# Router stage that prepares the first expert's high parts and rows, tanh moved into the mixing stage, and spacers ahead of matmul operands

## The chip, the core and the metric

The kernel runs on one core of a Trainium2 chip. Its engines work side by side and meet only at semaphores: TensorE (PE; its weight loads are PEld), VectorE (DVE), ScalarE (ACT), GpSimd (POOL) and SyncE (SP, which here issues DMAs). The metric is the device time of one execution in microseconds; less is better. Before the change the median of 3 runs is 1152.47 us (1152.2 to 1153.06).

## What is computed

One layer of a hybrid decoder, in float32, for 1024 prompt tokens and 64 sample tokens (1088 in all): an input projection, differential attention and a state-space scan, then the two stages with which the change deals, the output projection with its layer norm and the mixture of experts:

```python
mix = jnp.concatenate([a, s], axis=-1) @ lp['w_out']
x = layer_norm(DN_ALPHA * x + mix, lp['ln1_g'], lp['ln1_b'])
x = layer_norm(DN_ALPHA * x + moe(x, router_w, router_bias, w_gate, w_up, w_down), lp['ln2_g'], lp['ln2_b'])

def moe(x, ...):                       # 16 experts in 4 groups, top-2 inside one group
    scores = sigmoid(x2 @ router_w)    # route: group choice, top-2, weights normalised
    for e in range(N_EXPERTS):
        h = silu(x2 @ w_gate[e]) * (x2 @ w_up[e])
        out = out + gates[:, e:e + 1] * (h @ w_down[e])
```

## The kernel before

The program is a row of stages, each with a barrier over all engines behind it (L1264 and L1593 are lines of that kind in the profile). In their order: input projection and scan, attention, mixing, router, experts.

**Split products.** A float32 operand is split in a high part (rounded to float32r by a copy on ScalarE) and a low part (the difference, on VectorE). A product is three matmuls: high by high, high by low, low by high. Each matmul loads a 128x128 block of one operand and streams 512 columns of the other.

**Mixing stage** (`mix`, L1258). For 9 blocks of 128 tokens (the last has 64), `project_half` makes two halves of 512 columns with 24 matmuls each (L1387 to L1389): ap is loaded, wo0 and wo1 (high and low part of w_out) are streamed. Behind each half come either the 8 transposes of the normed rows (L1402) or the 16 small matmuls of the router's logits (L1412). VectorE makes the layer norm, ScalarE its square root (L1573), the copies of the transposes (L1582) and `keep_logits` (L1568), which copies the logits from PSUM to s.lgt. The gate and up weights of expert 0 are loaded to s.raw in this stage.

**Router stage** (`route`, L1590). ScalarE makes tanh of all logits (L1629, preceded by a table load), VectorE the sigmoid from it (L1689), and then a long chain of short operations in which nearly each waits for the one before (`ch(...)`). TensorE counts tokens (L1650, L1651) and later places them in blocks of 128 slots (L1657, semaphore placed). VectorE then writes the row numbers (s.held, L1755), on which GpSimd starts the gathers of the rows of blocks 0 and 1 (L1637, L1640, tile xg), and goes on with the tables that the experts' loops read: s.order, s.split_by, s.wtab, s.more_pairs (L1757 to L1786).

**Expert stage** (`experts`, L1799). It runs 25 blocks of 128 slots, sorted by expert. Of each block TensorE makes gate and up (psG, psU; 24 matmuls each), turns the next block's rows (psX, L1945), makes the down product of the block before (psY, 2 x 12 matmuls), and turns its own h (psH, L1977). ScalarE makes the high parts of the weights in quarters of a piece (`high`, L2015), VectorE the low parts (`low`, L2113). Rows go through `keep_x` (high, L2021) and `low_x` (low, L2118). Ahead of block 0 TensorE turns its rows, ScalarE runs high(0, 0), keep_x(0, 0), load_down(0) and high(0, 1), and VectorE low(0, 0), low_x(0, 0) and low(0, 1), in this order. Block 0's gate product waits for low_x and for the first quarter of low.

**Where operands lie.** Buffers are stacked from the left end of a partition in the order of the code, those marked right from the right end, each rounded up to 32 bytes. As the program before places them, whi, wlo, exs and ehs of the expert stage begin at 32 modulo 128 bytes, wi and xT of the input projection also at 32, ap of the mixing stage at 32, and wo0 and wo1 at 64. xg, on the right, begins at 0 modulo 128.

Of the kernel before, what the change touches and what calls it, by code (L numbers as in the profile page):

```python
# [1257 lines left out]
def mix(nc, io, s):  # L1258
# [5 lines left out]
    with ExitStack() as c:  # L1264
        sb = lambda n, sh, dt=F32: c.enter_context(nc.sbuf_tensor(n, sh, dt))
        sem = semaphores(nc, c)
        wo = [sb(f"wo{k}", [P, KD, D], F32R) for k in range(2)]
        wr = sb("wr", [P, KD, E])
# [39 lines left out]
        with nc.Block() as block:  # L1308
# [205 lines left out]
            def _(act):  # L1514
# [72 lines left out]
WIDE = (NSB + 2) // 2 * 2  # L1587


def route(nc, io, s):  # L1590


    with ExitStack() as c:  # L1593
# [15 lines left out]
        past = sb("past", [1, NSB + 1, E])  # L1609
# [12 lines left out]
        (seq, tanhed, ones_set, m_ready, counted, holds_ready, same_ready, placed, held_ready, idx_ready) = (  # L1622
            sem("ro_" + n) for n in "seq tanhed ones m_ready counted holds same placed held idx".split())
        parts = [slice(a, a + 6) for a in range(0, 2 * NBLK, 6)]

        with nc.Block() as block:
            @block.scalar
            def _(act):
                nc.scalar.activation(sc[:, :, :], s.lgt[:, :, :], ACT.Tanh, scale=0.5).then_inc(tanhed, 1)  # L1629
# [15 lines left out]
            def _(pe):  # L1645
# [14 lines left out]
                last.then_inc(placed, 1)  # L1660

            @block.vector
            def _(dve):
# [17 lines left out]
                nc.vector.memset(keep[:, :, :], 1.0)  # L1681
# [24 lines left out]
                tt(A(gate), A(gate), wide(ws[:, :], E), ALU.mult)  # L1706
                dve.wait_ge(counted, 1)
# [50 lines left out]
                ch(nc.vector.tensor_reduce(top[:, :], ne[:, :], AX.X, ALU.add))  # L1758
                ch(nc.vector.tensor_tensor_scan(w0[:, 0:E], ones[0:1, 0:E], ne[:, :], 0.0, ALU.mult, ALU.add))
                tt(s.slot_gate[:, :], s.slot_gate[:, :], held[:, 2, 0:NSB + 1], ALU.add)  # L1760
                ch(ts(w0[:, 0:E], w0[:, 0:E], ne[:, 0:1], None, ALU.subtract))
                ts(s.slot_gate[:, :], s.slot_gate[:, :], 1.0 / ALPHA, None, ALU.mult)
                among = past[:, 0:E, :]
                ch(tt(among, wide(count[0:1, 0:E], E), mid(w0[:, 0:E], E), ALU.is_gt))
                ch(nc.vector.tensor_reduce(eb[:, 0:E], among, AX.X, ALU.add))
                ts(s.order[:, :], eb[:, 0:E], E - 1.0, None, ALU.min)
                ch(ts(w0[:, 0:1], top[:, :], 1.0, None, ALU.add))
                ch(ts(eb[:, 0:E], count[0:1, 0:E], ne[:, 0:1], w0[:, 0:1], ALU.add, ALU.min))
                ch(ts(s.split_by[:, :], eb[:, 0:E], 4.0, None, ALU.mult))
# [586 lines left out]
```

## Time and profile before

| | before |
|---|---|
| median of 3 runs | 1152.47 us |
| the profiled execution | 1155.57 us |
| its span | 1153.52 us |
| TensorE busy | 1032.1 us (89%) |
| VectorE busy | 687.0 us (60%) |
| ScalarE busy | 526.9 us (46%) |
| GpSimd busy | 233.2 us (20%) |
| mean granted clock of TensorE | 0.944 |

A busy TensorE is not one at its peak: its matmuls overlap, so the pace is read from the distance of their starts and not from the duration that a row gives. The granted clock is the share of 2.4 GHz at which it may run; 0.50 is 1.2 GHz. Shares of the whole span say little here, since each stage has a limit of its own.

### The profile page before, as it was taken

Reading aid. Unit: us, or ns where it says so; the run is one execution under the profiler, and the core shown is the slowest. Engines: PE = TensorE matmul, PEld = TensorE weight load, DVE = VectorE, ACT = ScalarE, POOL = GpSimd, SP = SyncE. Lnnn points to the kernel's source line nnn. Section 1 sums busy time; section 2 is a strip of 40 time slices with the busy share of each in tenths; the row PEclk is TensorE's granted clock in tenths of the full one; section 3 lists DMA queues with packets and bytes.
Section 4 is the critical chain, followed back from the end, with each engine's and each line's share of the span. In section 5 each row is a group of like instructions: output and inputs, shape, how many; then the busy total and the mean of one; then the engine's idle time right before and its main releaser. Section 6 shows DMA issues by size and latency. Waiting matters only on the chain. (4 is left out here: it accounts for less than half of the span.)

```text
span 1153.5 us, 17852 instructions
## 1 busy us (share of the span) xinstructions
PE 1032.1 (89%) x5490; PEld 848.7 (74%) x5491; DVE 687.0 (60%) x1360; ACT 526.9 (46%) x902; POOL 233.2 (20%) x552
## 2 busy tenths in 40 slices
PE   7999999998799998999982599999999999999920
PEld 5887879888476786688862478888888888878810
DVE  4547367341689625466646566446666699676538
ACT  4232333433588735422210355444565688466434
POOL 0624455900200000000000112312222222132110
PEclk9998999999799999999995699999999999999965
DMA  7130241212750153733320766678769899988455
GB/s 244 54 109 19 70 121 44 73 38 66 276 176 2 45 164 110 299 110 110 110 83 18 309 223 211 186 242 287 250 222 311 282 330 382 367 296 271 126 143 203
DMA packets 52258, 201.34 MB, mean 175 GB/s; under 512 B 10115, under 2 KB 16131, under 8 KB 46051
## 3 DMA queue, kind: packets, MB, share of 16 engines
q1 hardware_dynamic: 41682, 138.43, 33.9%
q0 software_dynamic: 7488, 27.27, 10.0%
q10 hardware_dynamic: 3024, 34.87, 7.8%
q8 instruction: 32, 0.52, 0.2%
q14 instruction: 32, 0.25, 0.1%
HBM read 163.80 MB, written 36.73 MB: 174 GB/s over the span
## 5 line engine op out<-in xcount | busy, mean ns | idle before, releaser
L2113 DVE TENSOR_TENSOR wlo<-raw,whi 128x1024 fp32r<-128x1024 f32 x192 | 221.8, 1220 | 39.0 <-ACT whi L2015 38.8
L2015 ACT ACTIVATE whi<-raw 128x1024 fp32r<-128x1024 f32 x192 | 187.0, 1049 | 65.2 <-issue 32.7
L1956 PE MATMUL psG<-whi,exs 128*128 128x512 f32 x200 | 81.8, 409 | 8.8 <-DVE exs L2118 8.8
L1956 PE MATMUL psY<-whi,ehs 128*128 128x512 f32 x200 | 80.9, 404 | 4.1 <-DVE wlo L2113 4.1
L1958 PE MATMUL psG<-whi,exs 128*128 128x512 f32 x200 | 79.2, 396 | 0.0
L1957 PE MATMUL psG<-wlo,exs 128*128 128x512 f32 x200 | 79.0, 395 | 0.0
L1921 POOL DMA_INDIRECT acc<-eyb,idxs x25 | 40.9, 1634 | 187.5 <-ACT eyb L2033 187.5
L1958 PE MATMUL psY<-whi,ehs 128*128 128x512 f32 x200 | 78.7, 394 | 0.0
L1957 PE MATMUL psY<-wlo,ehs 128*128 128x512 f32 x200 | 78.5, 393 | 0.0
L1958 PE MATMUL psU<-whi,exs 128*128 128x512 f32 x200 | 78.1, 390 | 0.0
L1956 PE MATMUL psU<-whi,exs 128*128 128x512 f32 x200 | 77.8, 389 | 0.0
L1957 PE MATMUL psU<-wlo,exs 128*128 128x512 f32 x200 | 77.8, 389 | 0.0
L204 DVE CUSTOM_DVE_ANT_0 S<-psS,bias 128x128 f32<-128x128 f32 (+7 forms) x64 | 45.9, 755 | 37.9 <-DMA bias<-in_c_bias 29.6
L777 PE MATMUL pa<-xT,wi 128*128 128x288 f32 (+1 forms) x192 | 64.8, 337 | 1.1 <-DVE wi L955 1.1
L779 PE MATMUL pa<-xT,wi 128*128 128x288 f32 (+1 forms) x192 | 63.5, 331 | 0.0
L778 PE MATMUL pa<-xT,wi 128*128 128x288 f32 (+1 forms) x192 | 63.5, 331 | 0.0
L2021 ACT ACTIVATE exs<-psX 128x1024 fp32r<-128x1024 f32 x26 | 26.7, 1027 | 77.8 <-PE psX L1945 75.2
L777 PE MATMUL pa<-wi,xT 128*128 128x512 f32 (+1 forms) x144 | 58.8, 408 | 1.8 <-DVE wi L955 1.8
L1387 PE MATMUL pm<-wo,ap 128*128 128x512 f32 (+1 forms) x144 | 58.1, 403 | 0.7 <-ACT tg L1545 0.7
L778 PE MATMUL pa<-wi,xT 128*128 128x512 f32 (+1 forms) x144 | 57.2, 397 | 0.0
L779 PE MATMUL pa<-wi,xT 128*128 128x512 f32 (+1 forms) x144 | 57.2, 397 | 0.0
L1389 PE MATMUL pm<-wo,ap 128*128 128x512 f32 (+1 forms) x144 | 56.9, 395 | 0.0
(396 smaller groups left out, 2332.9 us busy)
## 6 DMA issues: line engine op xcount, KB each, us to landing
raw<-in_moe_w_gate SPq DMA_DIRECT2D x16, 2048.0 KB, 9.5
raw<-in_moe_w_up SPq DMA_DIRECT2D x16, 2048.0 KB, 9.7
raw<-in_moe_w_down ACTq DMA_DIRECT2D x16, 2048.0 KB, 8.4
w_raw<-in_w_in SPq DMA_DIRECT2D x27, 256.0 KB, 3.5
stg<-in_x_prompt SPq DMA_DIRECT2D x8, 512.0 KB, 4.3
kc<-in_cache_k SPq DMA_DIRECT2D x16, 256.0 KB, 2.9
vc<-in_cache_v SPq DMA_DIRECT2D x16, 256.0 KB, 3.2
mr<-in_w_out SPq DMA_DIRECT2D x8, 512.0 KB, 3.3
```

Of the source, the lines that this page charges most:

```text
L204: nc.vector.tensor_tensor_reduce(S[n % 2][j][:, 0:nk], psS[j][:, 0:nk], bias[:, h, (QB - 1 - i) * P:], -1.0, -NEG, ALU.add, ALU.min, nm[:, ...
L777: pe.matmul(out, *ops(0, 0), start=(k == 0), stop=False)
L778: pe.matmul(out, *ops(0, 1), start=False, stop=False)
L779: last = pe.matmul(out, *ops(1, 0), start=False, stop=(k == KD - 1))
L1387: pe.matmul(out, hi, wo[0][:, k, cols], start=(k == 0), stop=False)
L1389: last = pe.matmul(out, lo, wo[0][:, k, cols], start=False, stop=(k == KD - 1))
L1921: nc.gpsimd.indirect_dma_start(s.acc, bass.IndirectOffsetOnAxis(ap=idxs[:, 0:1], axis=0), yb[j][:, :], None, compute_op=ALU.add).then_inc( ...
L1956: pe.matmul(out, hi, w_hi, start=(k == 0), stop=False)
L1957: pe.matmul(out, hi, w_lo, start=False, stop=False)
L1958: last = pe.matmul(out, lo, w_hi, start=False, stop=(k == steps - 1))
L2015: nc.scalar.activation(whi[:, at], s.raw[:, at], ACT.Copy).then_inc(hi_made[i], 1)
L2113: nc.vector.tensor_tensor(wlo[:, at], s.raw[:, at], whi[:, at].bitcast(F32), ALU.subtract) \
```

## The change

- Spacers: 24 floats (96 bytes) ahead of wo and 8 floats (32 bytes) behind it in the mixing stage, 24 floats on the right below xg.
- `keep_logits` makes tanh instead of a copy for the last two blocks; for the first seven, one tanh over their 112 columns runs in the last turn of ScalarE's loop. The router's own tanh is gone, and the memsets that stood ahead of it move behind the gates.
- In the router ScalarE makes the eight quarters of whi for gate and up of expert 0; TensorE turns the rows of block 0 once they are gathered, and ScalarE copies them to x_hi. whi, that row buffer, psX and two semaphores are allocated outside the router for this. If the first expert is not expert 0, the expert stage makes whi again.
- In the expert stage the first turn_x, high(0, 0), keep_x(0, 0) and high(0, 1) are gone, and low_x(0, 0) goes ahead of low(0, 0).
- The router's tables are computed in another order: the comparison with `end` uses `far`, a number that is large for empty experts, so that a multiplication over 1 x 592 elements is gone, and it stands ahead of the wait for placed.

```diff
@@ mix @@
+        sb("mix_pad0", [P, 24])
         wo = [sb(f"wo{k}", [P, KD, D], F32R) for k in range(2)]
+        sb("mix_pad1", [P, 8])
...
-                    nc.scalar.activation(s.lgt[0:r, b, :], bk[6 + b % 2][0:r, 0:E], ACT.Copy).then_inc(l_kept, 1)
+                    func, scale = (ACT.Copy, 1.0) if b < QB - 1 else (ACT.Tanh, 0.5)
+                    nc.scalar.activation(s.lgt[0:r, b, :], bk[6 + b % 2][0:r, 0:E], func, scale=scale).then_inc(l_kept, 1)
...
+                    if b == QB:
+                        act.wait_ge(l_kept, QB - 1)
+                        nc.scalar.activation(s.lgt[:, 0:QB - 1, :], s.lgt[:, 0:QB - 1, :], ACT.Tanh, scale=0.5)
@@ route @@
-                nc.scalar.activation(sc[:, :, :], s.lgt[:, :, :], ACT.Tanh, scale=0.5).then_inc(tanhed, 1)
+                for i in range(2):
+                    for n in range(4):
+                        at = quarter(i, n)
+                        nc.scalar.activation(s.whi[:, at], s.raw[:, at], ACT.Copy)
+                act.wait_ge(s.x_turned, 1)
+                nc.scalar.activation(s.x_hi[:, :], s.psX[:, :], ACT.Copy).then_inc(s.x_kept, 1)
...
+                pe.wait_ge(s.gathered[0], 16)
+                xv = s.xg[0][:, :].rearrange("t (p k) -> t k p", k=KD)
+                for k in range(KD):
+                    last = pe.transpose(s.psX[:, k * P:(k + 1) * P], xv[:, k, :], s.ident[:, :])
+                last.then_inc(s.x_turned, 1)
...
-                nc.vector.memset(keep[:, :, :], 1.0)
...
-                ch(nc.vector.memset(keep[:, :, 0:1], 0.0))
-                ts(pad_row[:, :], tok[:, 0:1], float(N), None, ALU.add)
-                dve.wait_ge(tanhed, 1)
-                ch(ts(A(sc), A(sc), 0.5, 0.5, ALU.mult, ALU.add))
+                ch(ts(A(sc), s.lgt[:, :, :], 0.5, 0.5, ALU.mult, ALU.add))
...
+                ch(nc.vector.memset(keep[:, :, :], 1.0))
+                ch(nc.vector.memset(keep[:, :, 0:1], 0.0))
+                ts(pad_row[:, :], tok[:, 0:1], float(N), None, ALU.add)
                 dve.wait_ge(counted, 1)
...
                 ch(ts(ne[:, :], nb[0:1, :], 0.0, None, ALU.is_gt))
+                ts(far[:, :], ne[:, :], -FAR, FAR, ALU.mult, ALU.add)
+                nc.vector.tensor_reduce(top[:, :], ne[:, :], AX.X, ALU.add)
+                ch(nc.vector.tensor_tensor_scan(w0[:, 0:E], ones[0:1, 0:E], ne[:, :], 0.0, ALU.mult, ALU.add))
+                tt(far[:, :], far[:, :], end[0:1, :], ALU.add)
+                ch(ts(w0[:, 0:E], w0[:, 0:E], ne[:, 0:1], None, ALU.subtract))
+                ch(tt(A(past), wide(count[0:1, 0:NSB + 1], E), mid(far[:, :], NSB + 1), ALU.is_ge))
+
                 dve.wait_ge(placed, 1)
                 ch(ts(padded[:, :], held[:, 0, 0:NSB + 1], 0.0, pad_row[:, 0:1], ALU.is_equal, ALU.mult))
                 stt(s.held[:, 0:NSB + 1], held[:, 0, 0:NSB + 1], -1.0, padded[:, :], ALU.add, ALU.add).then_inc(held_ready, 1)
 
+                nc.vector.tensor_reduce(eb[:, :], A(past), AX.X, ALU.add)
+                ch(tt(among[:, :, :], wide(count[0:1, 0:E], E), mid(w0[:, 0:E], E), ALU.is_gt))
...
-                ch(tt(A(past), wide(count[0:1, 0:NSB + 1], E), mid(end[0:1, :], NSB + 1), ALU.is_ge))
-                ch(tt(A(past), A(past), mid(ne[:, :], NSB + 1), ALU.mult))
-                ch(nc.vector.tensor_reduce(eb[:, :], A(past), AX.X, ALU.add))
@@ experts @@
-        whi, wlo = sb("whi", [P, WCOLS], F32R), sb("wlo", [P, WCOLS], F32R)
+        whi, wlo = s.whi, sb("wlo", [P, WCOLS], F32R)
...
-                turn_x(0, 0, 1)
...
-                high(0, 0)
-                keep_x(0, 0)
                 load_down(0)
                 with act.If(entry(act, 0, 0, 1, E) > 1):
+                    for i in range(2):
+                        act.wait_ge(w_in[i], 32)
+                        for c in range(4):
+                            at = quarter(i, c)
+                            nc.scalar.activation(whi[:, at], s.raw[:, at], ACT.Copy).then_inc(again, 1)
...
-                high(0, 1)
+                for i in range(2):
+                    act.sem_inc(hi_made[i], 4)
...
+                low_x(0, 0)
                 low(0, 0)
-                low_x(0, 0)
                 low(0, 1)
@@ program @@
+                right("ex_pad", [P, 24])
+                s.whi = right("whi", [P, WCOLS], F32R)
+                s.x_hi = right("exs00", [P, D], F32R)
+                s.psX = w.enter_context(nc.psum_tensor("psX", [P, D], F32))
+                s.x_turned, s.x_kept = gather_sem("x_turned"), gather_sem("x_kept")
```

## Rows read from the trace of the kernel before

**Rows 1.** Table by stretches: stretch, busy us (count) per engine, clock, DMA share, GB/s.

```profile
477.70:597.00 119.30, 119.29 (x599) 97.22 (x600) 64.61 (x121) 25.81 (x69) 0.00 (x0) 1.00 0.35 134
...
649.70:655.50 5.80, 5.77 (x14) 4.57 (x15) 4.43 (x4) 1.62 (x2) 0.00 (x0) 0.50 1.02 425
...
667.00:1096.00 429.00, 427.50 (x2016) 357.60 (x2016) 281.83 (x276) 247.25 (x275) 100.59 (x115) 1.00 0.79 268
```

**Rows 2.** Waits of TensorE, 641 to 1130 us: total us, times, longest.

```profile
PE psG L1956 <- DVE exs L2118: 8.8, 3, 6.1
...
PE psY L1956 <- DVE wlo L2113: 4.1, 1, 4.1
```

**Rows 3.** Timeline of TensorE, mixing: start, duration, engine, line, operation, tiles, idle before.

```profile
514.92 0.48 PE L1387 MATMUL pm<-wo,ap 128*128 128x512 f32 x1
...
520.61 1.85 PE L1412 MATMUL pm<-wr,mxT 128*128 128x16 f32 x16
```

**Rows 4.** Timeline of TensorE: a down product of the experts, then the input projection.

```profile
696.61 0.48 PE L1956 MATMUL psY<-whi,ehs 128*128 128x512 f32 x1
...
702.18 0.39 PE L1977 MATMUL psH<-identz,ehh 128*128 128x128 f32 x2
...
19.82 0.48 PE L777 MATMUL pa<-wi,xT 128*128 128x512 f32 x1
...
25.38 1.05 PE L746 MATMUL pa<-identz,stg 128*128 128x128 f32 x8
```

**Rows 5.** Timeline from the last block's mixing to the router's end.

```profile
605.68 0.66 ACT L1582 ACTIVATE mxT<-pm 128x256 f32<-128x256 f32 x2 [3.65 <-PE pm L1402]
...
610.03 1.28 ACT L1629 ACT_TABLE_LOAD   x1 [1.54 <-PEq L1264]
...
610.14 0.18 DVE L1681 MEMSET keep<- 128x144 f32 x1 [5.69 <-PEq L1264]
...
610.29 0.06 DVE L1685 MEMSET edge<- 128x2 f32 x1
...
611.68 0.24 DVE L1689 TENSOR_SCALAR r_sc<-r_sc 128x144 f32<-128x144 f32 x1 [0.99 <-ACT r_sc L1629]
...
618.01 0.31 DVE L1710 COPY r_xx<-cnt 128x144 f32<-128x144 f32 x1
...
633.44 0.26 DVE L1754 TENSOR_SCALAR padded<-ps_held,pad_row 128x37 f32<-128x37 f32 x1 [2.51 <-PE ps_held L1657]
...
633.99 0.30 POOL L1637 COPY idxc<-held 128x1 int32<-128x1 int32 x2 [23.75 <-DVE held L1755]
...
634.47 1.18 POOL L1640 DMA_INDIRECT xg<-x1d,idxc  x1 [0.18 <-POOL idxc L1637]
...
636.47 0.76 DVE L1771 TENSOR_TENSOR past<-count,r_end 1x592 f32<-1x592 f32 x1
...
640.60 0.14 DVE L1786 TENSOR_SCALAR more_pairs<-r_nb 1x1 int32<-1x1 f32 x1
```

**Rows 6.** Lines L1640 and L1903: issue to landing; duration in ns, min/median/max, starts.

```profile
DMA to landing us min/median/max: 4.4/4.6/4.8
...
L1903 POOL COPY idxc<-held x25: 181/777/1553, 643.7 to 1080.4; 128x1 int32 x20, 128x1 int32<-128x1 int32 x5
```

**Rows 7.** Timeline of the start of the expert stage.

```profile
641.70 1.94 PE L1945 MATMUL psX<-identz,xg 128*128 128x128 f32 x8 [8.38 <-PEq L1593]
...
646.54 1.00 ACT L2021 ACTIVATE exs<-psX 128x1024 fp32r<-128x1024 f32 x1
...
648.37 1.22 DVE L2118 TENSOR_TENSOR exs<-psX,exs 128x1024 fp32r<-128x1024 f32 x1
...
649.50 4.62 DVE L2113 TENSOR_TENSOR wlo<-raw,whi 128x1024 fp32r<-128x1024 f32 x4
...
649.73 0.79 PE L1956 MATMUL psG<-whi,exs 128*128 128x512 f32 x1 [6.09 <-DVE exs L2118]
```

More of the change, by code:

```diff
@@ L1587, with quarter @@
 WIDE = (NSB + 2) // 2 * 2
+FAR = 4096.0
+def quarter(i, c):
+    a, n = PIECES[i][0], (PIECES[i][1] - PIECES[i][0]) // 4
+    return slice(a + n * c, a + n * (c + 1))
 def route(nc, io, s):
@@ L1621, in route @@
         held = c.enter_context(nc.psum_tensor("ps_held", [P, 3, WIDE], F32))
-        (seq, tanhed, ones_set, m_ready, counted, holds_ready, same_ready, placed, held_ready, idx_ready) = (
-            sem("ro_" + n) for n in "seq tanhed ones m_ready counted holds same placed held idx".split())
+        (seq, ones_set, m_ready, counted, holds_ready, same_ready, placed, held_ready, idx_ready) = (
+            sem("ro_" + n) for n in "seq ones m_ready counted holds same placed held idx".split())
         parts = [slice(a, a + 6) for a in range(0, 2 * NBLK, 6)]
@@ L1755, in _ @@
                 stt(s.held[:, 0:NSB + 1], held[:, 0, 0:NSB + 1], -1.0, padded[:, :], ALU.add, ALU.add).then_inc(held_ready, 1)
+                nc.vector.tensor_reduce(eb[:, :], A(past), AX.X, ALU.add)
+                ch(tt(among[:, :, :], wide(count[0:1, 0:E], E), mid(w0[:, 0:E], E), ALU.is_gt))
                 nc.vector.tensor_copy(s.slot_gate[:, :], held[:, 1, 0:NSB + 1])
[L1758 to L1769, printed above, removed]
-                ch(tt(A(past), wide(count[0:1, 0:NSB + 1], E), mid(end[0:1, :], NSB + 1), ALU.is_ge))
-                ch(tt(A(past), A(past), mid(ne[:, :], NSB + 1), ALU.mult))
-                ch(nc.vector.tensor_reduce(eb[:, :], A(past), AX.X, ALU.add))
+                ch(nc.vector.tensor_reduce(es[:, :], among[:, :, :], AX.X, ALU.add))
                 ch(ts(eb[:, :], eb[:, :], 1.0, top[:, :], ALU.add, ALU.min))
+                ts(w0[:, 0:1], top[:, :], 1.0, None, ALU.add)
+                ts(s.order[:, :], es[:, :], E - 1.0, None, ALU.min)
                 nc.vector.tensor_copy(s.wtab[:, 1, :], eb[:, :])
@@ L1778, in _ @@
                 ch(tt(new[:, 1:], eb[:, 1:], eb[:, 0:NSB], ALU.subtract))
+                tt(s.slot_gate[:, :], s.slot_gate[:, :], held[:, 2, 0:NSB + 1], ALU.add)
                 nc.vector.tensor_copy(s.wtab[:, 2, :], new[:, :])
+                ts(es[:, :], count[0:1, 0:E], ne[:, 0:1], w0[:, 0:1], ALU.add, ALU.min)
+                ch(ts(nb[:, 0:1], end[:, E - 1:E], 0.5, -0.25, ALU.mult, ALU.add))
+                ts(s.slot_gate[:, :], s.slot_gate[:, :], 1.0 / ALPHA, None, ALU.mult)
+                ts(s.split_by[:, :], es[:, :], 4.0, None, ALU.mult)
+                ch(ts(nb[:, 0:1], nb[:, 0:1], MAGIC, None, ALU.add))
                 ch(ts(w0[:, :], eb[:, :], top[:, :], None, ALU.is_lt))
                 tt(s.wtab[:, 3, :], new[:, :], w0[:, :], ALU.mult)
-                ch(ts(nb[:, 0:1], end[:, E - 1:E], 0.5, -0.25, ALU.mult, ALU.add))
-                ch(ts(nb[:, 0:1], nb[:, 0:1], MAGIC, None, ALU.add))
                 ch(ts(nb[:, 0:1], nb[:, 0:1], MAGIC, None, ALU.subtract))
@@ L1808, in experts @@
         sem = semaphores(nc, c)
-        whi, wlo = sb("whi", [P, WCOLS], F32R), sb("wlo", [P, WCOLS], F32R)
+        whi, wlo = s.whi, sb("wlo", [P, WCOLS], F32R)
         idxc, xg, gathered = s.idxc, s.xg, s.gathered
-        xs = [[sb(f"exs{j}{i}", [P, D], F32R) for i in range(2)] for j in range(2)]
+        xs = [[sb(f"exs{j}{i}", [P, D], F32R) if i + j else s.x_hi for i in range(2)] for j in range(2)]
         hs = [[sb(f"ehs{j}{i}", [P, FE], F32R) for i in range(2)] for j in range(2)]
@@ L1821, in experts @@
         psY = c.enter_context(nc.psum_tensor("psY", [P, D], F32))
[L1822 removed]
+        psX = s.psX
         psH = c.enter_context(nc.psum_tensor("psH", [P, FE], F32))
[L1824 to L1825 removed]
+        x_turned, x_kept = s.x_turned, s.x_kept
+        (idx_kept, x_split, g_made, gu_made, tanhed, halfway, act_done, h_turned, h_kept, h_split,
+         y_made, y_kept) = (sem("ex_" + n) for n in "idx_kept x_split g_made gu_made tanhed halfway "
                             "act_done h_turned h_kept h_split y_made y_kept".split())
@@ L1830, in experts @@
         w_in = [sem(f"ex_w{i}") for i in range(3)]
+        again = sem("ex_again")
         z = [s.raw[:, b * D:(b + 1) * D] for b in range(NBLK)]
@@ L1858, in from_block @@
             return type(b) is not int or b >= n
-        def quarter(i, c):
-            a, n = PIECES[i][0], (PIECES[i][1] - PIECES[i][0]) // 4
-            return slice(a + n * c, a + n * (c + 1))
         def entry(eng, row, b, lo, hi):
@@ L2040, in _ @@
                     act.sem_inc(hi_made[i], 4)
-                high(0, 0)
-                keep_x(0, 0)
                 load_down(0)
                 with act.If(entry(act, 0, 0, 1, E) > 1):
+                    for i in range(2):
[3 more added lines that the diff above has]
+                            nc.scalar.activation(whi[:, at], s.raw[:, at], ACT.Copy).then_inc(again, 1)
+                    act.wait_ge(again, 8)
                     act.wait_ge(w_in[2], 16)
                     load_down(1)
-                high(0, 1)
+                for i in range(2):
+                    act.sem_inc(hi_made[i], 4)
                 def block_(b, j, loads):
```

6 lines of the change are left out of this document (2 added, 4 removed).

## The prediction

> **What bounds the kernel now.** I start with the table by stretches, as it says for each stage whether TensorE fills it. In the mixing stage TensorE is busy for 119.29 of 119.30 us, and in the expert stage for 427.50 of 429.00 us from 667 on, both at the full clock; only the experts' first products, from 649.7 to 655.5 us, run at 0.50 of it, 1.2 instead of 2.4 GHz [rows 1]. Next, TensorE's waits name what ends last where it is not busy: it stands before the gate product 3 times for 8.8 us, 6.1 of them at the start of the expert stage, and once for 4.1 us before the last down product [rows 2]. Last, the timeline between mixing and experts, instruction by instruction, since there the end is set by a series of short operations and no sum of busy times shows it. So two kinds of time can be won: the pace of TensorE's own matmuls, and the serial stretch from the mixing stage's last product (597 us) to the experts' first matmul (649.73). That stretch is the mixing stage's tail, the router's chain on VectorE, a barrier, and a second chain: transposes of the gathered rows, ScalarE's four quarters of the gate's high parts, its copy of the rows, VectorE's low parts of both, gate [rows 7]. Once the experts run, TensorE alone sets their pace for hundreds of us, so a start that is x earlier should end x earlier: the later waits hang on TensorE's own progress (a down load is issued behind the block's tanh) and move with it.
>
> **1. The spacers, mixing stage.** The streamed operand of the projection, wo0 and wo1, lay at 64 modulo 128 bytes; 96 bytes ahead of it make that 32. The 32 bytes behind it keep ap, the loaded operand, at 32, where it was. In the expert stage whi, wlo, exs and ehs lie at 32 before the change too. whi and the first exs now go to the right-hand end, below xg, which begins at 0; the 96 bytes of ex_pad put them at 32 again, so this spacer only keeps what was. Is 32 better than 64? The trace has the same matmul (128x512, fp32r, 24 in a row, right after transposes) at either. Mixing, 64: 514.92 to 520.61 us, 5.69 us for 24 [rows 3]. Experts, 32: 696.61 to 702.18, 5.57 us; input projection, 32: 19.82 to 25.38, 5.56 us [rows 4]. The difference is 0.12 us for 24. The mixing stage has 9 blocks of 2 halves of 24, all on the path: 18 x 0.12 = 2.2 us; the last block has 64 rows and may save less, so I take **2.1 us**. Ends: 0, if it is not the address that makes the difference, and 2.5. A loss has no reason, since the rows at 32 are the fastest of this matmul in the trace.
>
> The Trainium skill (Advanced Engine Details and Errata, Memory Cachelines) says that SBUF is read in lines of 16 bytes and is at full speed from two accesses per line on. By that rule 32 and 64 are alike, both at a line's start, and the mixing stage would not change; the sum would be 2.1 us smaller. The rows of mixing and experts differ all the same.
>
> **2. Tanh in the mixing stage.** The router loses a table load of 1.28 us and a tanh of 0.32. Its first large operation, L1689, began at 611.68; of what stood ahead of it only four small memsets stay, the last at 610.29, and so it begins at about 610.3, 1.4 us earlier [rows 5]. The memsets of keep and the line of pad_row come back behind the gates, ahead of the wait for the counts; each chained, with the places that they had at 610.14 to 610.6, about 0.4 us. The counts' copy L1710 (618.01) followed the gates at once, so I find no cover there and count all of it. **Net 1.0 us**, between 0.8 and 1.4. In the mixing stage the table load and one tanh over 112 columns, 1.6 us, fall behind the last square root, ahead of the copies of the last transposes, before which ScalarE is idle for 3.65 us [rows 5]. Only keep_logits(7) waits behind them, and nobody for it. Hidden; with the cover gone up to 1.6.
>
> **3. The router's tables on VectorE.** Seven operations go ahead of the wait for placed. One is large, 1 x 592, like that of 0.76 us at 636.47; with the six small ones of 0.1 to 0.24 us that makes 1.6 us, in an idle time of 2.51 us before L1754 [rows 5]. No cost; without that cover 1.6. Behind the wait, of three operations over 1 x 592 only one stays (1.6 us off), top, the scan and its subtraction are gone (0.6), and independent short ones stand between chained ones (some 0.4): 2.6 us. VectorE's router would end at 640.74 - 1.0 - 2.6 = 637.1 us.
>
> **4. What takes its place.** The router's stage now waits for the gather of the first rows, 8 transposes and ScalarE's copy as well. The gather was issued at 634.47 and lands 4.4 us later [rows 5, 6]; now issued at 633.47, landed at 637.9. The transposes took 1.94 us at the low clock [rows 7]: 639.85. The copy took 1.00 us [rows 7]; with two hand-overs it ends at 641.0. That is later than VectorE's 637.1, and 0.25 us later than the old end of the stage. So the stage's end passes from VectorE's tables to the gather's chain, and the 2.6 us of part 3 buy nothing by themselves. GpSimd's two index copies (0.30 us together, at 633.99) now stand beside VectorE operations of 0.76 and 0.40 us; in the expert stage, beside VectorE's long ones, such a copy took 181 to 1553 ns [rows 5, 6]. Bounds 0 and 1.0 us; I take 0.15, near to the row in this stage. End: 641.15. ScalarE's eight copies of whi, as large as the one of 1.00 us, run from 610 to 618 under the router's chain; nobody there waits for them.
>
> The Trainium skill (SBUF — State Buffer, SBUF: two separate sides) says that a VectorE operation with two SBUF inputs and a GpSimd operation that reads SBUF exclude each other for their whole length. By it the one two-input operation near the index copies, 0.4 us long, could hold them for 0.4; the sum would be 0.25 us smaller.
>
> **5. The start of the experts.** Before, 9.0 us lay between the router's end (640.74) and the gate's first matmul (649.73). Now: barrier 0.95 (640.74 to 641.70), VectorE's three semaphore steps 0.2 (an estimate, 0 to 0.5), low_x 1.13 (648.37 to 649.50), the first quarter of low 1.2 (4.62 us for four, and its end), hand-over 0.13: 3.6 us [rows 7]. 641.15 + 3.6 = 644.75, **5.0 us earlier**. A quarter of low takes 1.16 us, TensorE six matmuls at 0.41 us for it (14 in 5.77 us [rows 1]), 2.5 us, so VectorE is not late again. low(0, 1) is due 8 us after low(0, 0) and comes 4.6 us after it. SP's next gate load waits for the last quarter of low(0, 0), some 0.5 us earlier than before, and ScalarE's down load goes out some 2 us earlier; block 2 needs them after 667 us.
>
> **6. The clock.** It came back 5.8 us after the first gate matmul. The transposes and products lie closer together now, so it may come after 3 to 7 us. A us at the low clock costs about 0.45 us (0.41 against 0.23 per matmul). I take no difference, and 1 us on either side.
>
> **Sum.** 2.1 + 5.0 = 7.1 us. The profiled execution took 1155.57 us (span 1153.52) and would take 1148.5; it is 3.1 us above the median of the runs shown, 1152.47. For the median: **1145.4 us**.
>
> **Rivals.** *The gather's chain is longer than I think*, through GpSimd's copies or a late landing: for it speak the copies of up to 1553 ns, against it that the router's two gathers land within 0.4 us of each other's time [rows 6]. It costs 1.5 to 2.5 us: 1147.4. *The address does nothing in the mixing stage*: only part 5 is left, 1147.5. Against it stand three stretches of one matmul, of which the two at 32 agree to 0.01 us; for it, that they differ in other things too. This is the result that the rule on lines gives. *The experts' matmuls get slower*: whi and the first exs lie elsewhere now. If what counts is not the place modulo 128 but where the two operands lie to each other, the experts' 75 groups of 24 could take 5.69 us like the mixing stage's. 75 x 0.125 = 9.4 us, a little more as up's 24 follow without a break: 10, against 7.1 won: 1155.4, slower. It decides from 3.9 ns per matmul (7.1 us by 1800). Against it: experts and input projection have their operands at quite different places and agree. *The change does not act as told*: transposes and copies are held back until after the barrier, the second chain stays serial, and tanh and address alone are won: 3.1 us, 1149.4. *A better case*, with an early clock and a shorter barrier: 1143.5.
>
> **How the numbers follow.** Forecast 0.62 (1144.0 to 1146.8), long gather 0.09, no effect of the address 0.11, better case 0.08, not as told 0.04, slower experts 0.06. The range of 1143.3 to 1148.3 leaves out the last two and the ends of the others. What a measurement can tell from no change is 0.2%, 2.3 us. Below 1150.2 lie all cases but the slower experts and half of the doubt in "not as told", less something for what I don't see: faster 0.89, same 0.06, slower 0.05.
>
> **What would show it.** Groups of 24 in the mixing stage at 5.57 us; L1689's successor 0.2 us after the router's first memset; in the router VectorE done 3 to 4 us before ScalarE's copy of the rows, which ends last; the first gate matmul at about 642.6; groups of 5.57 us in the experts as before, and the 4.1 us wait before the last down product. I am wrong if the experts' groups change, if the gather lands later than 4.4 us after its issue, or if a later wait for weights grows by what the start won.

## The result and the profile after

The changed kernel takes 1148.22 us (median of 18 runs, 1145.0 to 1151.23), the kernel before on the same chips 1152.89 us (18 runs). The ratio is 0.9968, with a 95% interval of 0.9957 to 0.998. That is 3.7 us of 1152.5, where 7.1 were forecast. It is faster, but by half of what was forecast: the ratio applied to the time shown before, 1152.47, gives 1148.8, beyond the range's slow end of 1148.3 (the median itself, 1148.22, is just inside it).

| | before | after |
|---|---|---|
| the profiled execution | 1155.57 us | 1148.61 us |
| its span | 1153.52 us | 1146.6 us |
| TensorE busy | 1032.1 us | 1029.9 us |
| mixing stage's first matmul | 477.7 | 474.5 |
| first matmul of the experts | 649.73 | 639.58 |
| from there to the end | 503.8 us | 507.0 us |

The spans differ by 6.9 us, nearly twice what the medians say. The mixing stage's first matmul alone is 3.2 us earlier, and nothing ahead of it was changed: those 3.2 us are a difference between two executions. What the change did is behind that point: 6.9 - 3.2 = 3.7 us, the same as by the medians. Of it, 6.9 us are won up to the experts' first matmul, and 3.2 are given back from there to the end. The first of these was forecast as 7.1, the second as nothing.

The windows of the kernel after (stretch, busy us and count of TensorE, weight loads, VectorE, ScalarE and GpSimd, clock, DMA share, GB/s):

```profile
474.50:591.90 117.40, 117.39 (x600) 97.45 (x601) 64.57 (x121) 25.71 (x69) 0.00 (x0) 1.00 0.36 135
639.60:642.70 3.10, 3.10 (x7) 2.46 (x8) 3.10 (x3) 0.00 (x0) 0.00 (x0) 0.50 1.08 425
...
656.40:659.80 3.40, 3.40 (x10) 2.63 (x9) 3.40 (x4) 2.21 (x3) 0.00 (x0) 0.50 0.47 174
656.90:1088.00 431.10, 430.91 (x2013) 357.72 (x2012) 280.99 (x275) 246.06 (x273) 99.30 (x115) 1.00 0.78 266
```

The mixing stage is as full as before and 1.9 us shorter in its window [rows 1]. Over the experts TensorE is as full as before too, so most of what was given back isn't a wait: the same products take longer. The waits of TensorE from 630 us on say so as well (total, times, longest):

```profile
PE psG L1975 <- DVE wlo L2135: 5.3, 1, 5.3
PE psY L1975 <- DVE wlo L2135: 4.1, 1, 4.1
PE psG L1975 <- DVE exs L2140: 1.8, 1, 1.8
```

The 4.1 us before the last down product are what they were [rows 2]. No wait has grown behind the start; one of 0.95 us before a gate product, the third of those that [rows 2] add up to 8.8, is even gone. So the pace of the products must be read, from the distance between groups. TensorE's timeline, first the mixing stage after (24 products of the projection from one start to the other), then one block of the experts after:

```profile
510.86 0.48 PE L1389 MATMUL pm<-wo,ap 128*128 128x512 f32 x1
516.40 1.07 PE L1414 MATMUL pm<-wr,mxT 128*128 128x16 f32 x9
...
711.08 0.47 PE L1975 MATMUL psG<-whi,exs 128*128 128x512 f32 x1
716.69 0.40 PE L1975 MATMUL psU<-whi,exs 128*128 128x512 f32 x1
722.25 0.27 PE L1964 MATMUL psX<-identz,xg 128*128 128x128 f32 x1
723.06 0.47 PE L1975 MATMUL psY<-whi,ehs 128*128 128x512 f32 x1
728.65 0.27 PE L1996 MATMUL psH<-identz,ehh 128*128 128x128 f32 x1
```

and gate and up of the same block in the kernel before (a down product of it is in [rows 4]):

```profile
720.35 0.48 PE L1956 MATMUL psG<-whi,exs 128*128 128x512 f32 x1
725.92 0.39 PE L1956 MATMUL psU<-whi,exs 128*128 128x512 f32 x1
731.38 0.27 PE L1945 MATMUL psX<-identz,xg 128*128 128x128 f32 x1
```

Mixing: 5.54 us for 24, where it was 5.69 [rows 3]. Experts: gate 5.57 became 5.61, up 5.46 became 5.56, down 5.56 became 5.59. The durations in the rows (0.48, 0.39) show nothing of it. The loss comes back in every block: from one up product to the next it was 17.79 us, and is now 17.91 and 17.95 by turns. Blocks alternate between two row buffers, and the change moved the high part of only one of them: where that one is read, the three medians are 5.615, 5.554 and 5.598 us, with the other 5.602, 5.500 and 5.590, before the change 5.574, 5.451 and 5.562. On average that is 0.142 us per block, and times 25 it makes **3.55 us**. (This and the other figures that are not the difference of two rows shown are medians or differences from the trace in ns, and can differ from the rows by 0.01.)

The stretch from router to experts, from the timeline after (start, duration, engine, line, operation, tiles, idle before and its releaser):

```profile
604.38 0.06 DVE L1705 MEMSET edge<- 128x2 f32 x1 [5.24 <-PEq L1264]
...
626.71 0.26 DVE L1784 TENSOR_SCALAR padded<-ps_held,pad_row 128x37 f32<-128x37 f32 x1 [1.01 <-PE ps_held L1676]
627.00 0.20 DVE L1785 SCALAR_TENSOR_TENSOR held<-ps_held,padded 128x37 int32<-128x37 f32 x1
627.26 0.30 POOL L1656 COPY idxc<-held 128x1 int32<-128x1 int32 x2 [22.75 <-DVE held L1785]
627.74 1.18 POOL L1659 DMA_INDIRECT xg<-x1d,idxc  x1 [0.18 <-POOL idxc L1656]
627.79 0.41 DVE L1788 TENSOR_TENSOR among<-count,r_w 1x256 f32<-1x256 f32 x1
...
631.14 0.14 DVE L1808 TENSOR_SCALAR more_pairs<-r_nb 1x1 int32<-1x1 f32 x1
632.30 1.97 PE L1683 MATMUL psX<-identz,xg 128*128 128x128 f32 x8 [5.71 <-DMA xg<-x1d,idxc]
634.31 1.02 ACT L1648 ACTIVATE exs<-psX 128x1024 fp32r<-128x1024 f32 x1 [22.31 <-PE psX L1683]
636.33 1.22 DVE L2140 TENSOR_TENSOR exs<-psX,exs 128x1024 fp32r<-128x1024 f32 x1 [5.04 <-PEq L1606]
638.30 9.17 DVE L2135 TENSOR_TENSOR wlo<-raw,whi 128x1024 fp32r<-128x1024 f32 x8 [0.75 <-ACTq L2069]
639.58 0.79 PE L1975 MATMUL psG<-whi,exs 128*128 128x512 f32 x1 [5.31 <-DVE wlo L2135]
```

This can be read against [rows 5, 7] best from `held`, the last step that both kernels do alike. VectorE's tables end 4.28 us behind its start (631.14 + 0.14 - 627.00), the copy of the rows 8.33 us behind it, and the gate's first matmul comes 12.59 us behind it. In the kernel before the tables ended 7.02 us behind it and the gate came after 16.00.

### The profile page after: what moved, and what is told of

Same layout as the page of the kernel before. It is cut to its first block and busy times, and to the rows that moved or that the text cites. A ratio compares the mean times of both kernels' runs of the same rounds, so it can differ in the third digit from the quotient of the medians.

```text
span 1146.6 us, 17847 instructions
## 1 busy us (share of the span) xinstructions
PE 1029.9 (90%) x5490; PEld 846.1 (74%) x5491; DVE 687.5 (60%) x1361; ACT 527.1 (46%) x902; POOL 232.0 (20%) x552
## 5 line engine op out<-in xcount | busy, mean ns | idle before, releaser
L2032 ACT ACTIVATE whi<-raw 128x1024 fp32r<-128x1024 f32 x184 | 179.2, 1048 | 30.4 <-PE psG L1977 19.8
L1389 PE MATMUL pm<-wo,ap 128*128 128x512 f32 (+1 forms) x144 | 57.5, 400 | 0.7 <-ACT tg L1547 0.7
L141 PE MATMUL psS<-ks,qT 64*128 64x512 f32 (+3 forms) x192 | 48.7, 556 | 9.4 <-DMA qT<-qd 8.3
```

The costliest lines, as they stand in the source:

```text
L141: last = pe.matmul(psS[j][:, a:a + m], s.qT[DH * j:DH * j + DH, h, i * P:(i + 1) * P], s.kT[DH * j:DH * j + DH, h, a:a + m], start=True, s ...
L1389: pe.matmul(out, hi, wo[0][:, k, cols], start=(k == 0), stop=False)
L2032: nc.scalar.activation(whi[:, at], s.raw[:, at], ACT.Copy).then_inc(hi_made[i], 1)
```

## The experiments

Two questions. Why do the experts' products take longer? The theory is now the rival of the prediction at a smaller size. What counts is not the place modulo 128 but whether all operands of neighbouring matmuls have the same place modulo a larger power of two. With 96 bytes of spacer, whi and the high part of the first row buffer lie at 160 modulo 256, wlo and the other row buffers at 32; before, all four were at 32. The rivals: the PSUM banks, as psX is now allocated first; the low parts' place; something in the traffic. And the second question: what ends last at the start, and why is it 3.4 us earlier and not 4?

Totals of single executions lie up to 6 us apart here (1145.0 to 1151.23 for the changed kernel). So a kernel that ran once is judged by marks in its trace, the distances between two named instructions, and only one that ran 6 times by its ratio too.

**Everything at one place modulo 256** (x1):

```diff
-                right("ex_pad", [P, 24])
+                right("ex_pad", [P, 56])
```

> The changed kernel with 32 more floats below xg, so that whi and the first exs move down by 128 bytes: still 32 modulo 128, but now at 32 modulo 256 like wlo, the other exs and ehs (in the changed kernel they are at 160). Theory A, operands that follow each other must begin at the same place modulo 256: the experts' groups of 24 go back from 5.61, 5.53 and 5.59 us (gate, up, down) to 5.57, 5.45 and 5.56, and the time falls by 25 x 0.14 = 3.5 us. Theory B, it is the region or the PSUM banks in which they now lie: the groups stay, and so does the time.

Measured: 1143.03 us (6 runs) against 1150.8 for the kernel before, ratio 0.9933 (0.9919 to 0.9947). The timeline of TensorE:

```profile
708.31 0.48 PE L1975 MATMUL psG<-whi,exs 128*128 128x512 f32 x1
713.88 0.39 PE L1975 MATMUL psU<-whi,exs 128*128 128x512 f32 x1
719.33 0.27 PE L1964 MATMUL psX<-identz,xg 128*128 128x128 f32 x1
```

Gate's and up's groups take 5.57 and 5.45 us again, and down's 5.56 (median), as before the change, and the ratio moves from 0.9968 to 0.9933, which is 4.0 us, against the 3.55 counted from the groups; the two intervals do not meet. One spacer of 128 bytes more gives back what the experts lost; at their first matmul nothing moved (12.59 us behind `held`, as after). Modulo 512 the buffers still differ in this kernel (32 and 288), at no cost.

**The low parts shifted, in the kernel before** (x2), so that nothing else of the change is there:

```diff
-        whi, wlo = sb("whi", [P, WCOLS], F32R), sb("wlo", [P, WCOLS], F32R)
+        whi = sb("whi", [P, WCOLS], F32R)
+        sb("ex_between", [P, 32])
+        wlo = sb("wlo", [P, WCOLS], F32R)
```

> The kernel before with 32 floats between whi and wlo: whi stays at 32 modulo 256, wlo, exs and ehs go to 160; all remain at 32 modulo 128, nothing changes sides. Theory A (same place modulo 256): the experts' groups become slower as in the changed kernel, 5.57, 5.45 and 5.56 us to about 5.60, 5.53 and 5.60, 3 to 5 us in all. Theory B (region or banks): the groups stay to 0.01 us.

Its timeline:

```profile
722.77 0.39 PE L1958 MATMUL psU<-whi,exs 128*128 128x512 f32 x1
728.26 0.27 PE L1947 MATMUL psX<-identz,xg 128*128 128x128 f32 x1
729.07 0.48 PE L1958 MATMUL psY<-whi,ehs 128*128 128x512 f32 x1
734.67 0.27 PE L1979 MATMUL psH<-identz,ehh 128*128 128x128 f32 x1
```

whi at 32 modulo 256, and wlo, exs and ehs at 160. All are at 32 modulo 128, and still up's group goes from 5.45 to 5.50 us and down's from 5.56 to 5.60, medians over the blocks. That is 0.08 us per block. The place alone does it, and not the code that was moved to the router. How much it costs depends on which operands differ: 0.08 here, 0.14 in the change. From one matmul to the next the start moves on by 227 ns all through up's group in the kernel before, but for the last; here the distances are 232, 226 and 228 ns, over and over. So the loss sits in the steady run of matmuls.

**The PSUM banks of the change, in the kernel before** (x4): psX allocated ahead of psG.

> The kernel before with psX allocated ahead of psG, so that the experts' PSUM tiles lie in the banks of the changed kernel (psX 0 and 1, psG 2, psU 3, psY 4 and 5), with every SBUF address as before. Theory A (SBUF place modulo 256): the experts' groups stay at 5.57, 5.45 and 5.56 us. Theory B in its form of PSUM banks: they go to 5.61, 5.53 and 5.59.

```profile
720.65 0.48 PE L1956 MATMUL psG<-whi,exs 128*128 128x512 f32 x1
726.22 0.39 PE L1956 MATMUL psU<-whi,exs 128*128 128x512 f32 x1
```

5.57 and 5.45: nothing. The banks are out.

**ap brought to the place of wo in the mixing stage of the kernel before** (x3), which puts neither operand at 32 modulo 128:

```diff
         wo = [sb(f"wo{k}", [P, KD, D], F32R) for k in range(2)]
+        sb("mix_pad1", [P, 8])
```

> The kernel before with 8 floats behind wo in the mixing stage: ap moves from 32 to 64 modulo 128 (192 modulo 256), where wo lies. Theory A (same place): the mixing stage's groups of 24 fall from 5.69 to about 5.55 us although nothing of it is at 32 modulo 128. Theory C, 32 modulo 128 is a good place as such: they stay at 5.69 or get worse.

```profile
511.40 0.48 PE L1388 MATMUL pm<-wo,ap 128*128 128x512 f32 x1
516.97 0.51 PE L1413 MATMUL pm<-wr,mxT 128*128 128x16 f32 x4
```

5.57 us for 24; the sum of all 432 products of the projection is 100.01 us, where it was 101.95 before and is 99.89 after. So the mixing stage's gain needs no 32: wo at 192 modulo 256 beside ap at 160 was slow, both at 192 is nearly as good as both at 32. The steady distance of the starts was 230 to 235 ns before, and is 227 in x3 and after the change (the last block, with 64 rows, apart). That fits the effect in the experts, seen from the other side.

**All of the experts' operands at 64 modulo 256** (x11, on x1):

```diff
+        sb("ex_left", [P, 8])
         whi, wlo = s.whi, sb("wlo", [P, WCOLS], F32R)
...
-                right("ex_pad", [P, 56])
+                right("ex_pad", [P, 48])
```

> The changed kernel with every operand of the experts' products at 64 modulo 256 (8 floats ahead of wlo on the left, 24 more below xg on the right). Theory A, only that they share a place counts: the experts' groups take 5.57, 5.45 and 5.56 us within 0.02, as at 32. Theory C, 32 modulo 128 is good as such: they are slower, toward the mixing stage's 5.69.

```profile
706.83 0.48 PE L1976 MATMUL psG<-whi,exs 128*128 128x512 f32 x1
712.38 0.39 PE L1976 MATMUL psU<-whi,exs 128*128 128x512 f32 x1
717.83 0.27 PE L1965 MATMUL psX<-identz,xg 128*128 128x128 f32 x1
```

Medians of 5.553, 5.443 and 5.543 us, against 5.574, 5.451 and 5.563 with all at 32. The common place matters most, but it isn't all: at 64 each block is another 0.05 us shorter, 1.2 us over 25 blocks. The steady distance is 227 ns at either place; what is shorter are the first ten or so distances of gate and down, behind transposes, and the last of up. Why is open.

**Tanh in the mixing stage alone** (x8, on the kernel before): the edits to `keep_logits` and the mixing loop, the router's tanh gone, its memsets moved behind the gates as in the change.

> The kernel before with the tanh alone moved into the mixing stage, and the memsets of keep behind the gates. By the steps of the prediction the operation that writes held comes 22.5 us after the router's first operation instead of 23.5, as VectorE's sigmoid starts 1.4 us sooner and the three moved operations cost 0.4; the mixing stage keeps its 132.5 us. Rival, the table load delays the mixing stage's end: that grows by up to 1.6 us.

```profile
599.22 1.28 ACT L1580 ACT_TABLE_LOAD   x1
...
608.31 0.06 DVE L1681 MEMSET edge<- 128x2 f32 x1 [5.42 <-PEq L1264]
...
630.92 0.20 DVE L1754 SCALAR_TENSOR_TENSOR held<-ps_held,padded 128x37 int32<-128x37 f32 x1
...
637.79 0.14 DVE L1785 TENSOR_SCALAR more_pairs<-r_nb 1x1 int32<-1x1 f32 x1
...
639.26 1.94 PE L1944 MATMUL psX<-identz,xg 128*128 128x128 f32 x8 [8.75 <-PEq L1597]
```

From the router's first VectorE operation to `held` it is 22.61 us (630.92 - 608.31), as in the change (627.00 - 604.38 = 22.62), against 23.59 in the kernel before. From the mixing stage's first matmul to the router's first operation it is 132.13 us, against 132.43 before: the table load at 599.22 has gone where nobody waits for it. The gate came 16.37 us behind `held` here, 0.37 later than before, though the tables ended 7.02 us behind `held` as there; what was later is the second gather's landing, to which x9 comes back.

**The tables back behind the wait for placed** (x6, on x1): the block of the kernel before in place of the new one.

> The changed kernel with whi at 32 modulo 256 and the router's tables in the old order and form, behind the wait for placed. Theory E, the gather's chain ends the router's stage and the new order of the tables buys nothing: VectorE ends 2.5 us later, at 6.7 instead of 4.1 us behind the operation that writes held, still ahead of ScalarE's copy of the rows (8.3 us behind it), and the first gate matmul stays 12.6 us behind held. Rival, the order is worth what it saves on VectorE: 2.5 us later.

```profile
631.21 0.14 DVE L1809 TENSOR_SCALAR more_pairs<-r_nb 1x1 int32<-1x1 f32 x1
...
636.77 0.79 PE L1976 MATMUL psG<-whi,exs 128*128 128x512 f32 x1 [5.30 <-DVE wlo L2136]
```

The start of `held` is 624.33. The tables end 7.02 us behind it instead of 4.28, and the gate comes 12.44 us behind it instead of 12.59. The reordering of the tables buys nothing in the changed kernel, as part 4 of the prediction had it: the copy of the rows ends after 8.20 us in any case.

**ScalarE's steps for the high parts ahead of the down load** (x5, on x1; x10 is the same kernel, run 6 times). In the timeline after, low begins 0.75 us behind low_x, released by ScalarE's queue, L2069: VectorE waits there for the semaphore steps that stand behind `load_down(0)`.

```diff
+                for i in range(2):
+                    act.sem_inc(hi_made[i], 4)
                 load_down(0)
...
-                for i in range(2):
-                    act.sem_inc(hi_made[i], 4)
```

> The changed kernel with whi at 32 modulo 256 and with ScalarE's two steps of hi_made ahead of load_down(0) instead of behind it. (The branch that makes whi again when expert 0 has no rows would come too late in this order; with these inputs it is not taken.) Theory D, the first low quarter waits for ScalarE, which signals only behind its table look-ups and its load: VectorE's 0.75 us of idle time between low_x(0, 0) and low(0, 0) goes, and the first gate matmul comes 0.7 us sooner after the barrier, 4.25 us before and 3.5 us after. Rival, the idle time is VectorE's own look-up of the table: nothing changes. The total is within the noise of one run either way.

```profile
628.02 0.20 DVE L1785 SCALAR_TENSOR_TENSOR held<-ps_held,padded 128x37 int32<-128x37 f32 x1
...
637.32 1.23 DVE L2140 TENSOR_TENSOR exs<-psX,exs 128x1024 fp32r<-128x1024 f32 x1 [5.02 <-PEq L1606]
638.46 3.48 DVE L2135 TENSOR_TENSOR wlo<-raw,whi 128x1024 fp32r<-128x1024 f32 x3
639.73 0.79 PE L1975 MATMUL psG<-whi,exs 128*128 128x512 f32 x1 [4.47 <-DVE wlo L2135]
```

low follows low_x at once, and the gate comes after 11.71 us instead of 12.59: 0.88 us.

> The run with the early steps of hi_made again, now timed (whi at 32 modulo 256). First gate matmul 11.7 us behind held, experts' groups at 5.57, 5.45 and 5.56 us. By its parts, 2.1 us of the mixing stage, 4.3 + 0.9 of the router and start and nothing lost in the experts, it should be 7.3 us under the kernel before, a ratio of 0.9937.

Over 6 runs: 1143.75 us, ratio 0.9938 (0.9914 to 0.9962), against 0.9933 for x1. The gate came after 11.72 us again, but 0.9 us is less than these totals can tell, and they don't show it.

**The rows behind the barrier again** (x7, on x5): transposes and copy of the first rows leave the router, and VectorE makes the first two quarters of low while they run.

```diff
-                act.wait_ge(s.x_turned, 1)
-                nc.scalar.activation(s.x_hi[:, :], s.psX[:, :], ACT.Copy).then_inc(s.x_kept, 1)
...
+                turn_x(0, 0, 1)
...
+                keep_x(0, 0)
...
+                low(0, 0, (0, 1))
                 low_x(0, 0)
-                low(0, 0)
+                low(0, 0, (2, 3))
```

> As the run with the early steps of hi_made, but the transposes of the first rows and ScalarE's copy of them go back behind the router's barrier, and VectorE makes two quarters of low(0, 0), then low_x(0, 0), then the other two. (Again only for inputs in which expert 0 has rows.) Theory E says that the gather's chain bounds this stretch: the barrier then runs while the gather lands, the transposes begin at the same 5.3 us behind held, the barrier between copy and low_x (1.0 us) and the first quarter behind low_x (1.2 us) leave the path, and with the 0.75 us of hi_made the first gate matmul comes 2.9 us sooner, 9.7 us behind held instead of 12.6. Rival, the barrier itself is what counts: the transposes move behind it and the gain is 0 to 1 us. Total by theory E: 2.9 us under the run with whi at 32 modulo 256, 1140.1 us by its 1143.0.

```profile
629.09 0.14 DVE L1801 TENSOR_SCALAR more_pairs<-r_nb 1x1 int32<-1x1 f32 x1
...
632.88 1.94 PE L1957 MATMUL psX<-identz,xg 128*128 128x128 f32 x8 [8.34 <-PEq L1606]
...
637.78 0.79 PE L1968 MATMUL psG<-whi,exs 128*128 128x512 f32 x1 [2.96 <-DVE exs L2136]
```

The median is 1144.58 us, with a ratio of 0.9943 (0.9922 to 0.9964), and the gate comes 12.83 us behind `held` (at 624.95), later than in x5. Expected were 9.7 us: a barrier that ends soon behind the tables. These end 4.28 us behind `held`, but the transposes start only after 7.93. What lies just ahead of that is the second gather's landing, 7.11 us behind `held`, a gather that nobody needs before block 1. From this a theory: the barrier lasts until every gather has landed that GpSimd issued ahead of it.

**The second gather behind the barrier** (x9, on x7) tests it:

```diff
-                for j in range(2):
+                for j in range(1):
                     pool.wait_ge(idx_ready, j + 1)
...
                 pool.sem_inc(idx_kept, 2)
+                nc.gpsimd.indirect_dma_start(xg[1][:, :], None, s.x1d,
+                                             bass.IndirectOffsetOnAxis(ap=idxc[1][:, 0:1], axis=0)) \
+                    .then_inc(gathered[1], 16)
```

> The run with the rows behind the barrier, and GpSimd's second gather behind the barrier too. (As there, only for inputs in which expert 0 has rows.) Theory F, the router's barrier waits until every gather that GpSimd issued has landed, 0.8 us behind the second one (landed 7.1 us behind held, first transposes at 7.9): with one gather, landed at 5.1, the transposes begin at 6.0 to 6.2 and the first gate matmul at 10.7 to 11.0 us behind held instead of 12.8. Rival G, the barrier waits for something else: the transposes stay at 7.9 and the gate at 12.8.

```profile
632.22 1.94 PE L1960 MATMUL psX<-identz,xg 128*128 128x128 f32 x8 [6.41 <-PEq L1606]
...
632.91 0.96 POOL L1937 DMA_INDIRECT xg<-x1d,idxc  x1 [4.76 <-POOLq L1606]
...
637.12 0.79 PE L1971 MATMUL psG<-whi,exs 128*128 128x512 f32 x1 [2.96 <-DVE exs L2139]
```

The tables end as early as in x7, but the transposes start 6.00 us behind `held` (626.22) instead of 7.93, and the gate comes after 10.90 instead of 12.83. One gather was left, landing at 5.23. So in x7, x9 and the kernel before the first transposes start 0.8 to 0.9 us behind the later of the two, tables and last landing (7.93 for 7.11, 6.00 for 5.23, 7.98 for 7.04). Three kernels made for other questions bear it out, as their second gather landed later than in the kernel before, while their tables ended 7.02 us behind `held` in each: x2, x3 and x8 have landings at 7.25, 7.46 and 7.53, and the first transposes at 8.06, 8.27 and 8.34, 0.81 us behind the landing each time. GpSimd's own instruction for the second gather can't be what the barrier waits for: in x7 it was over 3.2 us behind `held`, ahead of the tables.

Over 6 runs x9 took 1142.42 us, ratio 0.9935 (0.9911 to 0.9959). The totals do not tell x1, x10, x7 and x9 apart (0.9933, 0.9938, 0.9943, 0.9935); what the start gained is shown by the marks alone.

**Both findings together** (x12: x9 with the spacers of x11):

> The run with rows and second gather behind the barrier, and all of the experts' operands at 64 modulo 256 (only for inputs in which expert 0 has rows). If the two effects are apart from each other, as the theories say: experts' groups of 24 at 5.55, 5.44 and 5.54 us, first gate matmul 10.9 us behind held. Against the kernel before that is 2.1 us in the mixing stage, 0.9 ahead of held, 5.1 from held to the gate and 1.2 in the experts, 9.3 us, a ratio of 0.992.

1140.03 us (6 runs, 1138.91 to 1142.24) against 1150.77 for the kernel before, ratio 0.9909 (0.9889 to 0.9928). The groups are those of x11 (gate 5.55 us), and the gate comes 10.81 us behind `held`. It has the lowest ratio of the study, 10.5 us below the kernel before, and beats the changed kernel by 6.8 us by the two ratios; its interval meets those of x1 and x9. As told for x5, x7 and x9, it is right only for inputs in which expert 0 has rows.

The marks together, us behind the start of `held`:

| | tables end | first / second gather landed | transposes | copy ends | gate |
|---|---|---|---|---|---|
| before | 7.02 | 5.13 / 7.04 | 7.98 | 13.81 | 16.00 |
| after | 4.29 | 5.26 / 7.37 | 5.30 | 8.34 | 12.59 |
| tanh alone (x8) | 7.02 | 5.12 / 7.53 | 8.34 | 14.18 | 16.37 |
| tables late (x6) | 7.02 | 5.12 / 7.25 | 5.17 | 8.20 | 12.44 |
| high parts' steps first (x5) | 4.28 | 5.23 / 7.33 | 5.27 | 8.30 | 11.71 |
| rows behind the barrier (x7) | 4.28 | 5.06 / 7.11 | 7.93 | 11.32 | 12.83 |
| second gather later (x9) | 4.25 | 5.23 / 19.14 | 6.00 | 9.38 | 10.90 |

## Why it came out so, step by step

**Part 1, mixing: the sum was right, its reason was not.** The 432 products took 2.07 us less (101.95 to 99.89), where 2.1 were forecast; the last block, with 64 rows, saved only 0.02 us in its two halves. But the reason given, that operands at 32 modulo 128 are the fast ones, is wrong: x3 got the same with both at 192 modulo 256. What had been slow was that the two operands differ. From the start of the mixing stage to the router it is 2.56 us less. The remaining 0.5 us I can't place; the same stretch took 132.43 us in the kernel before, 132.28 and 132.66 in x2 and x4, which have its mixing stage, and 129.87 to 130.84 in the kernels with the changed one.

All places in this study are multiples of 32 bytes, and the groups still differ by 0.02 to 0.15 us. The Trainium skill's rule on lines of 16 bytes (Advanced Engine Details and Errata, Memory Cachelines), by which they would be alike, isn't the whole of it here.

**Part 1, experts: this step failed.** "This spacer only keeps what was" was the error. It kept the place modulo 128 and changed it modulo 256, and that costs 3.55 us over 25 blocks. Undoing it (x1) gave 4.0 us by the ratio. The rival "the experts' matmuls get slower" had the mechanism, where operands lie to each other, and priced it nearly three times too high: it took the mixing stage's 0.125 us for each of 75 groups, and the change costs 0.04 in gate's, 0.03 in down's and 0.05 to 0.10 in up's. The argument against it was that experts and input projection had "their operands at quite different places and agree". But within either stage all operands share one place modulo 256: 32 in the experts, 160 in the projection. Those rows spoke for the rival.

**Part 2, tanh: right.** 0.97 us by the trace of after, the same in x8 alone; 1.0 was forecast. Table load and tanh stayed hidden.

**Part 3, tables: right.** 2.7 us off VectorE's end (7.02 to 4.29 us behind `held`), forecast 2.6. The idle time ahead of `padded` fell from 2.51 to 1.01 us and took the moved operations in, six of them and not the seven counted. And it bought nothing (x6).

**Part 4, the gather's chain: right.** Landing 4.5 us behind the first issue, where 4.4 was set, transposes of 1.97 us, the copy ending last, 4.05 us behind the tables. The index copies took 0.30 us together, beside VectorE's operations, exactly as before, so the 0.15 us set for them didn't come. The two-input operation of 0.41 us that was feared began at 627.79, when the copies (627.26 to 627.56) were over. So what the Trainium skill says of such pairs (SBUF — State Buffer, SBUF: two separate sides) wasn't put to the test here. What I hadn't seen is a floor under this chain. The barrier waits for the landing of the second gather as well, 7.37 us behind `held`. It is hidden here, as the copy ends 1 us later (8.34). In the kernel before tables and second landing ended 0.02 us apart, 7.02 and 7.04. So that trace alone could not tell the one from the other. Moving the tables alone would have changed nothing there either; this was not run by itself, and follows from x7, and from x2, x3 and x8, where the landing came later than the tables and the barrier with it.

**Part 5, the start: right in kind, 0.6 us short.** Forecast were 4.0 us less from `held` to gate, measured 3.41. The term that was mis-sized is low_x up to low: forecast 1.13 us, measured 1.97 (636.33 to 638.30), as low(0, 0) waits 0.75 us for ScalarE's semaphore steps, which stand behind the down load in its queue. Those steps were passed over in the count. Barrier and VectorE's own steps took 1.0 us, where 1.15 were set, and low's first quarter with the hand-over 1.28, where 1.33 were. With ScalarE's steps ahead of the load (x5) the gate is 4.29 us earlier.

**Part 6, the clock: within its bound.** The clock came back 3.1 us behind the first gate matmul, where it took 5.8 us before [rows 1], and fell again from 656.4 to 659.8 us, behind a wait of 1.75 us. The first two gate groups took 8.29 + 5.59 = 13.9 us before and 7.10 + 7.19 = 14.3 after: 0.4 us, of the 1 us allowed. But the second fall isn't the change's doing as such. x5 and x10 are one kernel, both with that wait, and in x5 the two groups took 8.06 + 5.58 us, in x10 7.23 + 7.19. The kernel before had the same wait, and no second fall.

**The sum.** Forecast: 2.1 + 1.0 + 4.0 = 7.1 us won, nothing lost. Measured: 2.56 + 0.97 + 3.41 = 6.9 won, and 503.8 to 507.0, 3.2, given back. These 3.2 are 3.55 of the groups, some 0.4 at the low clock and 0.7 behind the last down product, less 1.3: in the kernel before one block took 19.13 us instead of 17.79, as its gate product stood waiting for 0.95 us at 1024.08, and none did so after. The wait and the 0.7 belong to those two executions: x3, x4 and x8 have the experts' code of the kernel before, and no such wait. The mechanism named beforehand as a rival was the one that decided, and it weighed 0.06 in the chances.

## What to carry to other kernels

Put the SBUF operands of matmuls that run one behind the other, loaded and streamed, at the same place modulo 256 bytes, and check it after every move of a buffer: here 128 bytes of spacer decide over 3.5 us. Whether the two operands of one matmul must agree, or those of neighbours, these runs don't tell. Read the cost from the distance between groups of equal matmuls, since a duration in a row doesn't show it. And what GpSimd has issued belongs to a barrier's chain: issue ahead of a barrier only the gathers that the next stage needs first.

## What the runs showed of the hardware that I had not expected

- 24 products of 128x512 in fp32r take 5.57 us when all operands have one place modulo 256 bytes, and up to 5.69 when they differ (mixing before, 192 beside 160). Three common places gave 5.57 (32, 192) and 5.55 us (64). In the steady run that is 227 ns from start to start, against 226 to 232 (x2) and 230 to 235 ns (mixing before). A shared place modulo 128 isn't enough (x2), and modulo 512 isn't needed (x1). What in the chip prefers this was not found.
- A stage's barrier here ends only behind the landing of the gathers that GpSimd issued ahead of it, also of one that no instruction of the stage waits for: the next stage's transposes began 1.93 us earlier behind `held` when the second gather was issued behind the barrier (x7 to x9), and 0.81 us behind its landing in x2, x3 and x8.
- How soon the clock comes back doesn't settle what it costs: it came back 2.7 us sooner after the change, yet the first two gate groups took 0.4 us longer in all, since a second fall of 3.4 us came 17 us behind the first product. One kernel can show it in one execution and not in the next (x10 and x5).
